# The first two units of the u projection interleaved by quarters of the weights, and the scan parameters' pieces moved to later units

### Which function is being tuned?

```python
xn = _rmsnorm(h, norm_g)
proj = jnp.einsum("bld,de->ble", xn, w_in)              # single combined projection
v_c, g_c, z_c, u_s, z_s, gl_c, gl_s = _split_columns(proj)
...
step = jnp.exp(log_step.astype(jnp.float32))[:, None]          # (G, 1)
lam_bar = jnp.exp(lam * step)                                  # ZOH: exp(Lambda*dt)
b_bar = ((lam_bar - 1.0) / lam)[..., None] * b_mat
bu = jnp.einsum("gph,blgh->blgp", b_bar, u32.astype(jnp.complex64))
...
y = y + d_skip * u32
```

### What does the change do?

A0 and A1 are each cut in four quarters `:0` to `:3` (four matmuls each, for one load of the weights each), and the quarters of both are interleaved with T2, N4, T3 and N5. Each of the two keeps its own PSUM bank meanwhile. The parameter pieces are issued two behind each A unit from A10 on (not A7) and one behind each B unit. The loads of the first `bc` tiles are issued after A14 instead of A12.

```diff
-        def uproj(i, nb):
+        ubank = {}
+
+        def uproj(i, nb, k0=0, k1=16):
             t = seq[i]
-            bk = 4 + ub[0] % 4
-            ub[0] += 1
+            if k0 == 0:
+                ubank[i, nb] = 4 + ub[0] % 4
+                ub[0] += 1
+            bk = ubank[i, nb]
...
-            for k in range(16):
+            for k in range(k0, k1):
                 mm(ps[bk], xmt(t, k), WU[nb].ap[:, k, :], k == 0, k == 15,
                    r=(XMB[t], WUB[nb][k // 4]), w=(PB[bk],), signal=(k == 15))
+            if k1 < 16:
+                return
...
-        order = ["T0", "N2", "T1", "N3"]
+        order = ["T0", "N2", "T1", "N3", "A0:0", "A0:1", "A1:0", "A1:1", "A0:2", "A1:2", "T2", "N4", "A0:3", "A1:3", "T3",
+                 "N5"]
         b_after = {10: 2, 11: 2, 12: 2, 13: 2, 14: 2, 15: 2}
         nbu = 0
-        for i in range(NSEQ):
+        for i in range(2, NSEQ):
...
+            elif ":" in o:
+                c = int(o.split(":")[1])
+                uproj(i, 0, 4 * c, 4 * c + 4)
             elif o[0] == "A":
                 uproj(i, 0)
-                if i >= 7:
+                if i >= 10:
                     next(par, None)
                     next(par, None)
-                if i == 12:
+                if i == 14:
                     for q in range(4):
                         load_bc(q)
...
             else:
                 uproj(i, 1)
+                next(par, None)
```

More of the change, by code:

```diff
@@ L874, in build @@
         for o in order:
-            i = int(o[1:])
+            i = int(o[1:].split(":")[0])
             if o[0] == "N":
```

### What did one profiled run look like?

One profiled execution on the slowest core, in us unless ns is written; L12 is line 12 of the kernel. 1 busy time (PEld: TensorE's weight loads), 2 busy tenths in 40 slices (PEclk: granted clock), 3 DMA queues, 4 the chain that ended last, 5 costly groups with the idle time before them and its releaser, 6 DMA issues.

```text
span 1654.9 us, 23294 instructions; the slowest of 8 cores (1650.1 to 1654.9 us)
## 1 busy us (share of the span) xinstructions
PE 1616.0 (98%) x9054; PEld 784.7 (47%) x9054; DVE 747.6 (45%) x1126; ACT 508.8 (31%) x741; POOL 144.7 (9%) x228
## 2 busy tenths in 40 slices
PE   5899999999999999999999999999999999999998
PEld 2444555555554444455444444444444444444444
DVE  4664699888840003566625211122222347443333
ACT  4754577777742110003312332111111000021112
POOL 1001233333320000000000000000000000000000
PEclk8999999999999999999999999999999999999999
DMA  8823255998449210024442534022221536454443
GB/s 217 226 87 52 49 112 97 140 136 153 96 90 178 39 23 6 12 36 61 69 53 39 90 52 64 1 38 39 39 40 38 165 115 212 153 167 152 153 152 119
DMA packets 60926, 155.43 MB, mean 94 GB/s; under 512 B 31425, under 2 KB 34625, under 8 KB 51649
## 3 DMA queue, kind: packets, MB, share of 16 engines
q0 software_dynamic: 13456, 58.20, 23.7%
q1 hardware_dynamic: 19618, 88.39, 16.5%
q10 hardware_dynamic: 27744, 7.34, 2.8%
HBM read 178.03 MB, written 40.89 MB: 132 GB/s over the span
## 4 chain that ended last, share of the span: by engine, by line
PE 93%; ACT 3%; DMA 2%; issue 1%; DVE 1%; POOL 0%; ACTq 0%; DVEq 0%; SPq 0%; POOLq 0%
PE ps L257 91%; DMA wu<-wu 2%; PE ps L276 2%; ACT cs L229 1%; DMA xt<-x 1%; ACT L229 1%; DVE xs L245 0%; ACT xs L231 0%; PE ps L260 0%; ACT gst L229 0%; ACT tt L229 0%; ACT jk L231 0%; POOL wu L279 0%; DVE h L245 0%; DVE amt L235 0%
## 5 line engine op out<-in xcount | busy, mean ns | idle before, releaser
L257 PE MATMUL ps<-xm,wr 128*128 128x512 bf16 x1280 | 296.0, 379 | 1.7 <-ACT gst L229 1.7
L257 PE MATMUL ps<-wb,xm 128*128 128x512 bf16 x1024 | 222.7, 379 | 0.0
L257 PE MATMUL ps<-xm,zr 128*128 128x512 bf16 x1024 | 222.3, 379 | 0.0
L257 PE MATMUL ps<-wo,m 128*128 128x512 bf16 (+1 forms) x1040 | 221.2, 376 | 0.0
L257 PEld LDWEIGHTS ps<-xm,wr 128*128 128x128 bf16 x1280 | 119.2, 98 | 127.8 <-issue 4.9
L257 PE MATMUL ps<-xm,gr 128*128 128x512 bf16 x768 | 169.7, 379 | 0.0
L257 PEld LDWEIGHTS ps<-wo,m 128*128 128x128 bf16 x1040 | 101.8, 98 | 119.5
L257 PEld LDWEIGHTS ps<-xm,zr 128*128 128x128 bf16 x1024 | 99.9, 98 | 119.2
L257 PEld LDWEIGHTS ps<-wb,xm 128*128 128x128 bf16 x1024 | 99.6, 98 | 118.9
L257 PE MATMUL ps<-wu,xm 128*128 128x512 bf16 x512 | 120.7, 394 | 13.1 <-DMA wu<-wu 7.7
L231 ACT ACTIVATE jk<-h 128x2048 bf16<-128x2048 f32 (+2 forms) x20 | 31.4, 1571 | 323.9 <-DVE h L245 323.9
(11 more groups left out here) (179 smaller groups left out, 1768.0 us busy)
## 6 DMA issues: line engine op xcount, KB each, us to landing
xt<-x SPq DMA_DIRECT2D x16, 1024.0 KB, 9.3
x<-x SPq DMA_DIRECT2D x16, 1024.0 KB, 8.3
out<-h SPq DMA_DIRECT2D x15, 1024.0 KB, 5.8
wr<-wm POOLq DMA_DIRECT2D x20, 512.0 KB, 11.8
gscr<-gst SPq DMA_DIRECT2D x20, 512.0 KB, 11.7
gr<-gscr SPq DMA_DIRECT2D x20, 512.0 KB, 4.4
wob<-wo POOLq DMA_DIRECT2D x8, 1024.0 KB, 26.3
zr<-wm POOLq DMA_DIRECT2D x16, 512.0 KB, 7.0
```

The costliest lines, as they stand in the source:

```text
L257: return S.op("pe", lambda e: e.matmul(out_, lhsT, rhs, start=start, stop=stop), r, w, signal=signal)
```

### What were the times without the change?

| | before |
|---|---|
| median of 3 runs | 1657.9 us (1656.29 to 1807.56) |
| profiled execution, own time | 1656.59 us |
| its span, slowest core | 1654.9 us |
| PE busy | 1616.0 us (98%) |
| DVE busy | 747.6 us (45%) |
| ACT busy | 508.8 us (31%) |
| the chain that ended last | PE 93%, ACT 3%, DMA 2%, issue 1%, DVE 1% |

### What was predicted before the run?

PE fills 98% of the span, nearly without a gap from 84.54 us, so moving that point earlier moves the end; 1657.9 - 4 (interleaving) - 4.5 (pieces) = 1649.4 us, range 1643 to 1656.

### What happened to the run time?

Run time went down by 0.6%.

| | before | after |
|---|---|---|
| median | 1657.8 us (5 runs) | 1647.88 us (5 runs, 1645.71 to 1648.43) |
| ratio to before | | 0.994, 95% interval 0.9925 to 0.9956 |
| profiled execution, own time | 1656.59 us | 1648.34 us |
| its span, slowest core | 1654.9 us (core 7) | 1646.8 us (core 3) |
| mean granted clock of the cores | 0.993 to 0.996 | 0.996 to 0.999 |

The account below looks back on a forecast made before the run.

Parts of the forecast that it names:

- The interleaving starts A2 3.5 to 5.5 us sooner, of which 4 last: Before A2: A1's first twelve matmuls and T2 leave the path behind A0's last weights; A2 at 36.5 to 38.5, 4 us kept.
- There is room in the DMA engines, so the lead lasts: At 40 to 50 us: DMA engines only 0.64 busy, 3.6 us of room, so x loads can start sooner.
- The pieces give back up to 7.6 us, of which 4.5 are kept: At A9 and A10: waits of 2.1 and 3.3 us behind VectorE's pieces, plus slow matmuls; part returns as waits, 4.5 kept.
- The clock after the wait costs A10's group 2.2 us: Behind A10's wait: 48 matmuls take 13.13 us, against 10.9 at the rate of 41.85; counted in the 7.6 us.
- The packed pieces in the groups of 11 us are absorbed: At A10 to A13: moved pieces fall where each group lasts about 11 us and should be absorbed.
- The way in which the change might have ended slower: Packed pieces hold T copies, B0 waits for weights: both gains lost, 3 us of waits with slow clock added, 1661 us.

### Why the prediction held, and where its terms were off

The forecast was 1649.4 us, in a range of 1643 to 1656; 1647.88 was measured. The main cause of the gain is that the scan parameters' pieces no longer stand ahead of the copies and norms on which PE waits: moving the pieces alone brought 7.9 of the 9.9 us. The interleaving alone brought 3.3 us. The sum of the two is 11.2; that both together bring less lies within the intervals of the times, but the starts in the traces show it too. The units are named as in the kernel: N is the norm of a tile, T its transposes with the copy into `xm`, A its 16 matmuls with the first half of the weights, B those with the second half, and the number is the tile's place in the order. At T12, behind which PE has hardly a gap for some hundreds of us, the pieces alone gained 9.7 us on the median of the eight cores, the interleaving alone 4.3, both together 11.8.

Both mechanisms were right, and both sizes were off, in opposite directions: 4 us were kept for the interleaving, which brought 3.3 alone and about 2 on top of the moved pieces; 4.5 were kept for the pieces, which brought 7.9 alone and about 6 on top of the interleaving. That the forecast lies only 1.5 us from the result is in part luck.

**The interleaving starts A2 3.5 to 5.5 us sooner, of which 4 last.** Right in its mechanism, somewhat large. A2 starts 4.2 us sooner on the median core (41.4 to 37.2), with a new wait in front of T3 of 0.4 to 2.6 us, which the prediction did not have. Tile 3 is normed too late for its new place, since its load lands at about 30 to 32 us in both kernels. At T9 the lead is 5.0 us (66.7 to 61.7). With the interleaving alone it shrank to 3.1 at T11 and to 3.3 us in the time. The lead is lost at the tile of unit 10: its norm began only 3.5 us sooner (62.2 against 65.7, median), held by its load on seven of eight cores. The norm of unit 11 waited for no load there; it followed 7.6 us later, as before.

**There is room in the DMA engines, so the lead lasts.** Half right. From 40 to 50 us their share rose from 0.64 to 0.91, read on the slowest core of each kernel (over all eight cores from 0.58 to 0.91 before to 0.88 to 1.00 after). From 50 to 80 us it was 0.94 to 1.01 before and 1.00 to 1.01 after, so the room ended there. In the changed kernel the x tile of unit 11 landed 1.6 us sooner than before (median of the cores, 69.97 against 68.34, by the request that GpSimd issues when it has landed), while PE stood 5 us ahead at T9. With half rows loaded for five of the tiles, T11 came 3.1 us sooner than in the changed kernel on the median core; the time, 1645.8 us, was 2.1 us lower, which the scatter of the runs does not set apart from it. So part of the lead returns as waits for x, and the two parts overlap: on top of the moved pieces the interleaving moved T12 by 2.1 us on the median core (86.7 to 84.6), alone by 4.3 (96.4 to 92.1).

**The pieces give back up to 7.6 us, of which 4.5 are kept.** This term was the more wrong in size. The prediction struck off 3.1 us for waits that would come back. Moved alone, the pieces brought 7.9 us, more than the 7.6 from which that was struck off. With the interleaving already there, moving them took the time from 1653.8 to 1647.9, 5.9 us (6.5 by the ratios, 0.9979 against 0.994).

Two things were left out. First the wait of 1.81 us at T11, which ends when the norm of unit 11 is done: that norm had itself been held up by the pieces, so the wait was theirs too. Second, how the pieces act: the prediction spoke of VectorE alone. With the first piece alone back behind A7 the kernel took 1649.7 us and T12 came 3.5 us later on the median core. That piece costs VectorE 0.2 us. It is the Exp on ScalarE that waits 2.42 us for its clamp on VectorE, holds T9's copy behind it, and brings two table loads of 1.28 us. It stretches the way from the norm of unit 10 to that of unit 11 to 7.6 us on all eight cores, where 3.6 are enough without it, and by itself it puts T11 where all the early pieces together put it (76.5 and 76.6 us). The second piece adds a wait the other way: with all early pieces in place its multiply on VectorE stands 1.73 us for that Exp, with VectorE's half of T9's copy behind it.

The rest, 4.1 us between the kernel with the first piece back and the one with the interleaving alone (1653.8), goes with the remaining early pieces. It arises between T11 and T12, where PE waits 3.3 us at A10 and then runs 48 matmuls at a lower clock; ahead of the copy for which A10 waits stand, among others, the two multiplies of 1.2 us each. These pieces were not put back one by one.

The Trainium skill, ScalarE: Activation LUTs, section "What ACT_TABLE_LOAD costs", gives about 1283 ns for the load and about 1380 ns for a drain with it. The load agrees with the trace (1.28 us); before the second load ScalarE stood only 0.08 us, so a drain of that size doesn't show here.

**The clock after the wait costs A10's group 2.2 us.** Right in kind. The group of 48 matmuls (A10 and two B units) took 11.9 to 13.4 us on seven of eight cores before, and 10.52 on all eight after; that is 1.8 us on the median core. With the interleaving alone it took 12.0 (median), with the pieces moved 10.5.

**The packed pieces in the groups of 11 us are absorbed.** Right in the changed kernel, and by a small margin. With the pieces moved alone three of eight cores waited once, 0.3 to 1.2 us, for a T copy behind them; in the changed kernel none did. The way in which the change might have ended slower, lost gains and waits for the weights at the first B unit, did not come in any run.

**What came back later.** The latest core is 10.0 us ahead at T12 and only 8.1 at the end of the profiled span (1654.9 to 1646.8). Nearly all of the loss lies in one place 590 us further on. A transpose waits 2.3 us for VectorE (`amt`) in both kernels. PE's timeline there, before (core 7), then after (core 3):

```profile
687.80 0.61 PE L276 MATMUL ps<-idp,a 128*128 128x128 bf16 x8 [2.32 <-DVE amt L235]
688.24 3.62 PE L257 MATMUL ps<-wb,xm 128*128 128x512 bf16 x16
```

```profile
677.99 1.01 PE L276 MATMUL ps<-idp,a 128*128 128x128 bf16 x8 [2.31 <-DVE amt L235]
678.80 4.92 PE L257 MATMUL ps<-wb,xm 128*128 128x512 bf16 x16
```

And the stretch around it (busy us of each engine, granted clock, DMA share, GB/s), before, then after:

```profile
660.00:700.00 40.00, 37.68 (x264) 18.53 (x263) 20.19 (x23) 2.51 (x5) 0.70 (x3) 1.00 0.08 12
```

```profile
660.00:700.00 40.00, 37.69 (x274) 19.17 (x273) 24.79 (x26) 2.73 (x6) 0.70 (x3) 0.96 0.11 19
```

The wait is the same, but around it the granted clock fell (0.96 over 40 us), the 16 matmuls took 4.92 us instead of 3.62, and the stage of the `wb` matmuls, from its first to its last, 236.3 us instead of 234.6. So what moved the early part by 10.0 us moved the end by less, not by a wait but by the clock.

### What carries over to other kernels?

Small work that fills an engine's idle share is only free where the instruction behind it in that engine's order is not waited for. Ask of each such piece which copy or norm stands behind it, on every engine that it touches and through every table that it swaps, and put it where those have slack. A wait put down to a norm or a load may still be caused by a piece that held the norm's first instruction. And when a wait in front is removed, look for the next transfer that sets the pace: here the stretch from 50 to 80 us, with the DMA engines at 1.0, handed on only part of the lead.

### What did the runs show of the hardware?

The same wait of 2.3 us at about 680 us cost a stretch of slower clock in some cores and nothing in others. Before, the granted clock stayed at 1.00 around it on all eight cores; after, it fell to 0.96 (over 660 to 700 us) on five of eight; with the interleaving alone on one, with the pieces moved alone on three, with only the first piece back on five, and with less of x loaded on five. The program of that stage is the same in all of them; what differs is the time at which the wait comes. The cost was 1.5 to 1.8 us: the stage of the `wb` matmuls took 236.1 to 236.4 us on the five cores and 234.4 to 234.7 on all others, before and after. The wait at A10 in the kernel before shows the same: 3.29 us on all eight cores, and then a group of 48 matmuls of 10.52 us on one of them and 11.9 to 13.4 on seven.

By the Trainium skill, TensorE: Matmul & The Clock Gate, section "Part 1: The HAM clock gate", the window in which activity is watched runs freely and does not start anew with the kernel. Equal gaps with unequal clocks agree with that, but no run here shows the windows, and that the place of the gap in one decides is an argument only. By the same section's account of when the clock falls, this gap of 2.3 us should not lower it; it did on five cores, and the measurement decides. A change that only shifts a later stage in time can thus lose or gain a microsecond or two there.
